# Feed-forward entry: the first four up outputs projected from rows without the norm's factor

## The diff under test

The first four up outputs are projected with `project` from hg, which is h times the gain g_ffn, without the norm's factor per token; ScalarE makes hg tile by tile behind the squares. The first of them is interleaved with the last two sums of squares. ScalarE takes the four results into `up`, and VectorE multiplies them by rs (the norm's factor) and makes the tap that ScalarE makes for the others. The other 40 outputs are split as before. The first split weight units of the stage (two, where it was three) are rounded after the last square of h and ahead of the norm's root. The buffer hg takes a free part of the arena.

```diff
--- before.py
+++ after.py
@@ -44,6 +44,8 @@
 ARENA = 31872
 AT_QK, AT_SCORES, AT_COLS = 14408, 20552, 26104
 MLA_END = 16240
+
+UP_EARLY = 4
 FFN_END = 2064 + (FT + DT) * T1
 W_HI_RW, XG_LO = 15888, 25904
 CB = 16
@@ -424,6 +426,7 @@
 
         up = area(0, 4, T1 + 2)
         upc = area(1040, 4, T1)
+        hg = area(20000, DT, T1)
         prod = area(2064, FT, T1)
         down = area(taken[0], 8, T1)
         assert taken[0] == FFN_END
@@ -565,10 +568,11 @@
         unit_start = list(range(0, 64, UB)) + list(range(128, 384, UB))
         first_units = len(unit_start)
         ffn_block = int(starts[92])
-        ffn_units = (2 * FT * DT + DT * FT) // UB
-        unit_start += [ffn_block + i * UB for i in range(ffn_units)]
+        ffn_units = ((2 * FT - UP_EARLY) * DT + DT * FT) // UB
+        unit_start += [ffn_block + (UP_EARLY + i) * UB for i in range(ffn_units)]
+        up_units = first_units + 2 * FT - UP_EARLY
         ffn_end = len(unit_start)
-        rw_block = ffn_block + ffn_units * UB
+        rw_block = ffn_block + (UP_EARLY + ffn_units) * UB
         unit_start += [rw_block + i * UB for i in range(GATES_WHOLE, GATES_FIRST)]
         unit_start += [rw_block + (i + 1) * UB for i in range(GATES_FIRST, PAIRS + 3 * PAIRS)]
         rw_pairs, rw_end = ffn_end + PAIRS - GATES_WHOLE, len(unit_start)
@@ -584,7 +588,7 @@
 
         def down_units(b):
 
-            return min(first_units + 2 * FT + 3 + FT * (b + 1) // UB, ffn_end)
+            return min(up_units + 3 + FT * (b + 1) // UB, ffn_end)
 
         def ends_output(i):
 
@@ -957,10 +961,23 @@
                         ins.then_inc(S("proj_done"), 1)
             for _m in range(6):
                 project(lambda k: conv[:, 16 + k, :], DT, T1)
-            project_and_sum(lambda k: gr[:, k, :], DT, T1, "merged")
-
-            for m in range(2 * FT):
-                project_split(u_hi, u_lo, DT, None if m else "u_lo_ready", DT)
+            for m in range(DT):
+                project(lambda k: gr[:, k, :], DT, T1, None if m else "merged")
+                if m >= 2:
+                    sum_tile(m - 2, DT, T1)
+            b = free_bank()
+            for k in range(DT):
+                if k == DT - 2:
+                    sum_tile(DT - 2, DT, T1)
+                    sum_tile(DT - 1, DT, T1)
+                pe.wait_ge(S("hg_ready"), k + 1)
+                ins = nc.tensor.matmul(b[:, 0:T1], weights(), hg[:, k, :], start=k == 0, stop=k == DT - 1)
+            ins.then_inc(S("proj_done"), 1)
+            for m in range(1, UP_EARLY):
+                project(lambda k: hg[:, k, :], DT, T1)
+
+            for m in range(UP_EARLY, 2 * FT):
+                project_split(u_hi, u_lo, DT, "u_lo_ready" if m == UP_EARLY else None, DT)
             for m in range(DT):
                 project_split(prod_hi, prod_lo, FT, None if m else "prod_split")
             pe.wait_ge(S("norm_mix"), 1)
@@ -1391,6 +1408,9 @@
                     if b >= 1:
                         act.wait_ge(S("h_tile"), base + b)
                         norm_square(h[:, b - 1, META:], b - 1, T1)
+                        nc.scalar.activation(hg[:, b - 1, :], h[:, b - 1, META:], ACT.Copy, scale=V("g_ffn", b - 1))\
+                            .then_inc(S("hg_ready"), 1)
+                split_hi(first_units + 2)
                 norm_root(T1, D)
 
             def take_and_square(out, slot, b=None, **kw):
@@ -1585,13 +1605,14 @@
             nc.scalar.activation(gd, gd, ACT.Sigmoid).then_inc(S("gates_ready"), 1)
             taken_n[0] += 8
             act.wait_ge(S("merged"), 8)
-            split_hi(first_units + HALVES)
             take_for_sum(conv, 0)
-            for t in range(DT):
-                act.wait_ge(S("u_tile"), DT + t + 1)
-                nc.scalar.activation(u_hi[:, t, :], u[:, t, 0:T1], ACT.Copy).then_inc(S("u_hi_ready"), 1)
-
             act.wait_ge(S("up_zeroed"), 1)
+            for b in range(UP_EARLY):
+                take(up[:, b, 2:])
+                if b < 2:
+                    for t in range(4 * b, 4 * b + 4):
+                        act.wait_ge(S("u_tile"), DT + t + 1)
+                        nc.scalar.activation(u_hi[:, t, :], u[:, t, 0:T1], ACT.Copy).then_inc(S("u_hi_ready"), 1)
 
             def up_silu(m):
                 act.wait_ge(S("upc_ready"), m + 1)
@@ -1612,18 +1633,22 @@
                 act.wait_ge(S("ffn_prod"), m + 1)
                 nc.scalar.activation(prod_hi[:, m, :], prod[:, m, :], ACT.Copy).then_inc(S("prod_hi_ready"), 1)
 
-            for m in range(FT):
-                split_hi(first_units + 2 * m + 3)
-                if m >= 1:
+            up_silu(0)
+            for m in range(2, FT):
+                n = first_units + 2 * m - UP_EARLY
+                split_hi(n + 3)
+                if m > 2:
                     up_silu(m - 1)
-                if m >= 2:
-                    act.wait_ge(S("ffn_prod"), m - 1)
+                act.wait_ge(S("ffn_prod"), m - 1)
                 take_up(m, 0)
-                split_hi(first_units + 2 * m + 4)
+                if m == 2:
+                    up_silu(1)
+                split_hi(n + 4)
                 take_up(m, 1)
-                if m >= 1:
-                    round_prod(m - 1)
-            split_hi(first_units + 2 * FT + 3)
+                if m == 2:
+                    round_prod(0)
+                round_prod(m - 1)
+            split_hi(up_units + 3)
             up_silu(FT - 1)
             round_prod(FT - 1)
             root_table()
@@ -2203,8 +2228,9 @@
                 if t:
                     ins.then_inc(S("norm_mix"), 1)
 
-            split_both(first_units + HALVES)
+            V_.memset(up[:, :, 0:2], 0.0).then_inc(S("up_zeroed"), 1)
             add_to_h(conv, 68 + 16, 0)
+            split_both(first_units + 2)
             norm([u[:, t, 0:T1] for t in range(DT)], [h[:, t, META:] for t in range(DT)],
                  [V("g_ffn", t) for t in range(DT)], T1, "u_tile")
             for t in range(DT):
@@ -2212,14 +2238,14 @@
                 dve.wait_ge(S("u_hi_ready"), DT + t + 1)
                 V_.tensor_tensor(u_lo[:, t, :], u[:, t, 0:T1], u_hi[:, t, :].bitcast(F32), ALU.subtract).then_inc(S("u_lo_ready"), 1)
 
-            V_.memset(up[:, :, 0:2], 0.0).then_inc(S("up_zeroed"), 1)
             def lower_prod(m):
 
                 dve.wait_ge(S("prod_hi_ready"), m + 1)
                 V_.tensor_tensor(prod_lo[:, m, :], prod[:, m, :], prod_hi[:, m, :].bitcast(F32), ALU.subtract).then_inc(S("prod_split"), 1)
 
             for m in range(FT + 1):
-                split_both(first_units + 2 * m + 3)
+                n = first_units + 2 * m - UP_EARLY
+                split_both(n + 3)
                 if m >= 1:
                     dve.wait_ge(S("up_silu"), m)
                     dve.wait_ge(S("upc_ready"), m)
@@ -2228,9 +2254,15 @@
                 if m >= 2:
                     lower_prod(m - 2)
                 if m < FT:
-                    split_both(first_units + 2 * m + 4)
+                    split_both(n + 4)
                     dve.wait_ge(S("proj_taken"), 92 + 2 * m + 2)
                     s = 2 * (m % 2)
+                    if 2 * m < UP_EARLY:
+                        link(V_.tensor_tensor(up[:, s:s + 2, 2:], up[:, s:s + 2, 2:], over(rs[:, 0:T1], 2), ALU.mult))
+                        for j in range(2):
+                            ins = V_.tensor_scalar(upc[:, s + j, :], up[:, s + j, 2:], V("ffn_conv_w", 2 * 44 + j * FT + m),
+                                                   V("ffn_conv_b", j * FT + m), ALU.mult, ALU.add)
+                        link(ins)
                     for tap in range(2):
                         for j in range(2):
                             w = V("ffn_conv_w", tap * 44 + j * FT + m)
```

## What the kernel has to compute

```python
def rmsnorm(x, g):
    xf = x.astype(jnp.float32)
    r = lax.rsqrt(jnp.mean(xf * xf, axis=-1, keepdims=True) + EPS)
    return (xf * r) * g

def causal_dwconv(x, w):
    K, T = w.shape[0], x.shape[1]
    xp = jnp.pad(x, ((0, 0), (K - 1, 0), (0, 0)))
    y = xp[:, K - 1:K - 1 + T] * w[K - 1]
    for k in range(K - 1):
        y = y + xp[:, k:k + T] * w[k]
    return y
...
        merged = jax.nn.sigmoid(gate_r) * y_ret + jax.nn.sigmoid(gate_d) * y_dn
        h = h + merged @ w_o[l]

        u2 = rmsnorm(h, g_ffn[l])
        up = causal_dwconv(u2 @ w_up[l], ffn_conv_w[l]) + ffn_conv_b[l]
        a, b = jnp.split(up, 2, axis=-1)
        h = h + (jax.nn.silu(a) * b) @ w_down[l]
```

## Baseline

| | |
|---|---|
| time, median of 3 | 1666.81 us (1666.17 to 1669.82) |
| profiled execution | 1670.69 us, span 1668.9 us |
| mean granted TensorE clock | 0.978 |
| TensorE matmul busy | 1581.4 us (95%) |
| VectorE busy | 964.2 us (58%) |
| ScalarE busy | 826.6 us (50%) |
| chain that ended last | PE 85%, DVE 6%, ACT 5%, issue 2%, DMA 1% |

### Its profile

The page is one execution under the profiler, slowest core; times in us unless marked ns, Lnnn a source line. Parts: engine busy times, 40 slices in busy tenths (PEclk is TensorE's granted clock), DMA queues, the critical chain, the costliest instruction groups (busy, mean ns, idle before and its releaser), DMA issues.

```text
span 1668.9 us, 27048 instructions
## 1 busy us (share of the span) xinstructions
PE 1581.4 (95%) x10666; PEld 1359.3 (81%) x10666; DVE 964.2 (58%) x1865; ACT 826.6 (50%) x2038; POOL 103.3 (6%) x53
## 2 busy tenths in 40 slices
PE   5999899999989999888999999999999899999997
PEld 4698777887879999777898898899888775778775
DVE  2257477445258875877677777777762135655501
ACT  4155434444157764465666666666652115444310
POOL 2144100000000000010000000000000001122100
PEclk9999999999989999999999999999999989999989
DMA  7264323221445555131111111111102523222210
GB/s 301 102 248 146 111 76 103 74 76 63 140 151 177 183 197 177 51 127 53 50 52 52 52 51 52 52 52 51 52 27 76 201 81 122 102 102 76 76 51 25
DMA packets 26157, 167.36 MB, mean 100 GB/s; under 512 B 3632, under 2 KB 6064, under 8 KB 6448
## 3 DMA queue, kind: packets, MB, share of 16 engines
q1 hardware_dynamic: 24848, 164.53, 28.2%
q10 hardware_dynamic: 1184, 1.11, 0.2%
HBM read 164.58 MB, written 1.05 MB: 99 GB/s over the span
## 4 chain that ended last, share of the span: by engine, by line
PE 85%; DVE 6%; ACT 5%; issue 2%; DMA 1%; POOL 0%; DVEq 0%; SPq 0%; ACTq 0%; POOLq 0%
PE bank L693 8%; PE bank L709 8%; PE bank L710 8%; PE bank L711 8%; PE bank L1046 4%; PE bank L1029 3%; PE bank L847 3%; PE bank L793 3%; PE bank L1196 3%; PE bank L1180 3%; PE bank L723 3%; PE bank L1059 2%; PE bank L1031 2%; PE bank L1030 2%; PE bank L732 2%
## 5 line engine op out<-in xcount | busy, mean ns | idle before, releaser
L625 DVE TENSOR_TENSOR w_lo<-ring,w_hi 128x1024 fp32r<-128x1024 f32 x102 | 128.3, 1260 | 119.5 <-ACT w_hi L1376 118.9
L1376 ACT ACTIVATE w_hi<-ring 128x1024 fp32r<-128x1024 f32 x138 | 145.3, 1056 | 75.8 <-PE bank L711 49.3
L625 POOL TENSOR_TENSOR w_lo<-ring,w_hi 128x1024 fp32r<-128x1024 f32 x36 | 93.4, 2594 | 918.3 <-ACT w_hi L1376 918.3
L709 PE MATMUL bank<-u_hi,w_hi 128*128 128x256 f32 (+1 forms) x480 | 138.0, 287 | 6.4 <-DVE u_lo L2213 6.1
L711 PE MATMUL bank<-u_hi,w_lo 128*128 128x256 f32 (+1 forms) x480 | 137.8, 287 | 0.0
L710 PE MATMUL bank<-u_lo,w_hi 128*128 128x256 f32 (+1 forms) x480 | 137.6, 287 | 0.0
L1344 ACT ACTIVATE arena<-bank 128x272 f32<-128x272 f32 (+2 forms) x161 | 65.4, 408 | 145.2 <-PE bank L711 59.4
L1029 PE MATMUL bank<-x_hi,w_hi_rw 128*128 128x272 f32 x384 | 136.0, 354 | 0.6 <-issue 0.6
L693 PE MATMUL bank<-arena,ring 128*128 128x272 f32 (+1 forms) x512 | 119.3, 392 | 2.0 <-ACT arena L1344 0.8
L693 PEld LDWEIGHTS bank<-arena,ring 128*128 128x128 f32 x512 | 98.5, 193 | 20.8 <-ACT arena L1344 1.6
L1031 PE MATMUL bank<-x_hi,ring_lo 128*128 128x272 f32 x384 | 111.6, 291 | 0.0
(11 more groups left out here) (445 smaller groups left out, 4110.2 us busy)
## 6 DMA issues: line engine op xcount, KB each, us to landing
ring<-wstream SPq DMA_DIRECT2D x151, 1024.0 KB, 4.9
con<-consts SPq DMA_DIRECT2D x1, 2520.0 KB, 15.4
h<-xT SPq DMA_DIRECT2D x1, 1024.0 KB, 6.1
arena<-wlora ACTq DMA_DIRECT2D x1, 1024.0 KB, 4.8
outT<-h SPq DMA_DIRECT2D x2, 512.0 KB, 2.9
arena<-decays SPq DMA_DIRECT2D x2, 384.0 KB, 5.6
arena<-decays SPq DMA_DIRECT2D x1, 256.0 KB, 5.7
vec<-vecs SPq DMA_DIRECT2D x1, 252.5 KB, 5.8
```

Of the source, the lines that this page charges most:

```text
L625: ops.tensor_tensor(lo, whole, hi.bitcast(F32), ALU.subtract).then_inc(S(signal), 1)
L709: nc.tensor.matmul(b[:, 0:T], hi, x_hi[:, k, :], start=k == 0, stop=False)
L1376: nc.scalar.activation(hi, whole, ACT.Copy).then_inc(S("w_hi_ready"), 1)
```

## Timing with the edit

The edit hardly moved the run time (-0.32%).

The changed kernel takes 1662.2 us (median of 7, 1656.9 to 1662.7) against 1666.8 us before. The ratio is 0.9968, with a 95% interval of 0.9955 to 0.998: faster by 0.3%. One execution of the kernel before took 3220.7 us, nearly twice its others; the ratio leaves it out, and no trace shows why.

The account below looks back on a forecast made before the run. TensorE was taken to bound the stretch. Savings of 6.14 + 2.5 + 0.79 + 0.4 less 2.3 give 7.5 us gross, 5.5 us net after the new wait: 1661.3 us, range 1657.8 to 1665.0.

Parts of the forecast that it names:

- The idle time: Before the up projection: TensorE's 6.14 us wait for the first rounded row remainder goes, covered by 13.8 us of early work.
- The clock: First 26 up-projection matmuls after the pause: they run at granted clock 0.50, losing about 2.5 us, which the change saves.
- The dearer matmuls: Four early up outputs at full precision, 3.45 us each against 2.87 us split: 2.3 us more.
- The wait in the mixer's last projection: At the stage's second output, where ScalarE rounds weights before its first take: 0.79 us, should go as the rounding moves.
- The new wait: At the split outputs' start: only two weight units ready, the third's low half 2 to 2.5 us after TensorE wants it.
- The waits among the sums of squares: Small TensorE waits at the sums of squares before the up projection: 0.4 us counted as saved.

## Afterwards

### Why the prediction was right, and where it was off

**The main cause.** The norm before the feed-forward part stood in TensorE's way: it had no input while the root, the reciprocal, the scaled rows and their two parts were made. In the kernel before this was 6.14 us of idle time, and then 5.60 us at a granted clock of 0.50, the 1.2 GHz level. Four up outputs that need only h times the gain now run in that time, and from the merge's end to the down projection the kernel takes 161.0 us where it took 167.9. With the same four outputs projected from the normed rows, and all else kept but the multiply by the factor, which those rows hold already, the stretch took 169.7 us and the kernel 0.17% longer than before. So the gain is the order of factor and matmul, not the lighter rounding work.

**The idle time (6.14 us).** The prediction said that the early outputs, 13.8 us of work, would cover the norm. Right: all of the idle time went, though two weight roundings and their remainders had been put into the norm's chain. The last sum of squares ended at 469.0, VectorE had the rows' remainders ready by 478.0, and TensorE turned to them at 479.8, so 1.9 us were to spare. With fewer than four early outputs nothing was run.

**The clock (2.5 us).** The prediction said that the half clock behind the pause would go with it. Right. With the pause filled by 13 matmuls that nobody reads, and nothing else changed, the clock behind it stayed at 1.00 and the stretch fell by 2.4 us. Over a quarter of what the pause cost was thus not idle time. The Trainium skill ("TensorE: Matmul & The Clock Gate", What's actually happening) has two clock levels, 1.2 and 2.4 GHz, of which the lower is the state of an idle array; the rows agree, 0.50 behind 5.4, 6.1 and 9.3 us of idle time, and 1.00 behind the 1.35 us wait that the change brought.

**The dearer matmuls (2.3 us against).** Right as a term. An output takes 16 records in 3.45 us at full precision and 24 in 2.87 us when split, in both traces: 4 x 0.58 = 2.3 us.

**The wait in the mixer's last projection (0.79 us).** The prediction put it at the second of that projection's eight outputs, down to ScalarE's weight rounding ahead of its first take, and said that it would go when the rounding moved. It went. It stood before the third output, which needs the bank of the first. The rounding was not all of it: ScalarE also waited 1.84 us for weights there and then loaded the root's table for 1.28 us, and both were out of the way afterwards, the load at 411.6 us in idle time. By itself that move costs more than it saves: without the early outputs the pause grew from 6.14 to 9.26 us, and the stretch by 2.1 us.

**The new wait (2 to 2.5 us against).** The prediction said that TensorE would wait for the third split weight unit, since only two are ready and VectorE has two rounds to do first, each the factor's multiply, the scalings and the taps of one pair of early outputs. Right in its place and cause, too large in size: 1.35 us. The rounds came out as estimated (3.3 us measured, 3.2 estimated), and so did the table load (1.28 us). From the first round's start at 477.9 to the third unit's low half it is 8.0 us (two rounds, a wait of 1.2 for the silu, the product 0.4), and TensorE wanted that unit at 485.9, when VectorE had only begun it. The prediction gives no time for the start of the first round or for TensorE's need, so which of them was off by the 0.7 to 1.2 us stays open. With that unit parted in VectorE's wait for the silu, the 1.35 us went, waits of 0.25 and 0.24 us came up later, and the stretch was 1.0 us shorter.

**The sum.** The prediction took the saving as 5.5 us, with the small end, 2.0 us, for the new wait; the stretch shows 6.9. Of the 1.4 us between them the new wait makes 0.65. The waits among the sums of squares, which the prediction put at 0.4, were 0.35 and 0.30 us: 0.25 more. The rest is how idle time is read: 6.14 us is counted from the modelled end of the last matmul, while the weight loads of the same place stood 6.51 us. So the stretch adds up as 6.5 (pause) + 2.5 (clock) + 0.8 (the mixer's last projection) + 0.65 (sums of squares) - 2.3 - 1.35 = 6.8 us. The sum is rough by about 0.2 us, as it takes the new wait by the matmuls; by the weight loads that is 1.5 us. By 6.9 of 1666.8 us the ratio would be 0.9959; measured is 0.9968, with 0.9955 to 0.998, so both lie in the interval.

That the median of 1662.2 us lies only 0.9 us from the forecast of 1661.3 is in part luck. The forecast saving was 1.4 us too small for the stretch, and the medians differ by 4.6 us, less than the stretch's 6.9. The profiled execution of the kernel before, 1670.7 us, lies 3.9 us above its kernel's median, and it has one trace; how much of that excess lies in the stretch is not shown.

**The rest of the spans.** The two profiled executions differ by 8.5 us. Of this 0.7 us lie ahead of the stretch and 0.9 behind it, where both kernels do the same work. Those 0.9 us are the balance of larger parts: from the down projection to the place below the changed kernel loses 1.8 us, and in the next 25 us it gains 2.7. The same 68 matmul records of that place, before and after (a window's bounds, its length, then busy time and count of PE, PEld, DVE, ACT and POOL, the granted clock, DMA share and GB/s):

```profile
1334.90:1360.00 25.10, 21.94 (x68) 16.97 (x69) 8.81 (x15) 4.76 (x13) 0.00 (x0) 0.74 0.13 44
```

```profile
1329.08:1351.50 22.42, 19.25 (x68) 14.99 (x69) 8.81 (x15) 4.77 (x13) 0.00 (x0) 0.85 0.14 49
```

The mean granted clock is 0.74 in one and 0.85 in the other, while TensorE's pauses before and within them are the same in both (4.5 and 3.2 us). Such stretches come out longer or shorter in one execution than in another, and no part of that is to be put down to the change. It is why a span of one execution against another misjudges a change of this size.

### What to carry to other kernels

A norm's factor per token is a scale on the columns of what follows, so it can be applied to the result of a projection as well as to its input; a few outputs projected without it fill the wait for the norm, if the result is scaled before anything that isn't linear. Take as many as cover the chain (here TensorE had 10.9 us of them left behind the last sum of squares, and the chain took 9.0), and price the pause with the half clock behind it, not by its idle time alone. Then look at what was prepared during the pause before: here a buffer that had been filled three deep started two deep, and the engine that fills it had got more to do.

### What was not expected of the hardware

The silu's table load took 1.28 us, and the silu started 0.01 us after it (480.62, 481.91). The Trainium skill ("ScalarE: Activation LUTs", What ACT_TABLE_LOAD costs) has about 1.38 us of drain beside the 1283 ns of the load itself; in this trace the load follows the take before it (480.22, 0.39 us) by 0.01 us, so the measured price of the switch is 1.3 us. It began before VectorE had the silu's input, so of VectorE's wait of 1.19 us only 0.7 us were the load's (481.2 to 481.9); the rest was the silu itself.

At a clock of 0.50 the split matmuls slow down less than the full-precision ones: a record of the first takes 0.215 us against 0.120 us, 1.8 times as long, and one of the second 0.430 us against 0.215, twice as long (26 and 13 records in 5.6 us).
